# Stick-breaking attention: the order of score and mask matmuls of two heads

## The diff under test

Each unit issued score, score, mask, mask (head 0, head 1, head 0, head 1). Now it issues score and mask of head 0, then score and mask of head 1. The operands, shapes and banks are the same, and so are the waits and the one semaphore increment, behind the last mask.

```diff
                 m, w = u % 2, width(u)
                 for j in range(2):
                     half = slice(j * 64, j * 64 + 64)
-                    pe.matmul(c.bank[2 * m + j][:, 0:w], c.qt[half, u // 2, m * P:m * P + P],
-                              c.kt[half, u // 2, 0:w], start=True, stop=False)
-                for j in range(2):
-                    mm = pe.matmul(c.bank[2 * m + j][:, w - P:w], c.ident[:, :], c.unseen[:, :],
-                                   start=False, stop=True)
+                    bank = c.bank[2 * m + j]
+                    pe.matmul(bank[:, 0:w], c.qt[half, u // 2, m * P:m * P + P], c.kt[half, u // 2, 0:w],
+                              start=True, stop=False)
+                    mm = pe.matmul(bank[:, w - P:w], c.ident[:, :], c.unseen[:, :], start=False, stop=True)
                 mm.then_inc(scored, 1)
```

## The computation

```python
for blk in range(S // Q_BLOCK):
    q0 = blk * Q_BLOCK
    end = q0 + Q_BLOCK
    qb = q[:, :, q0:end]; kb = k[:, :, :end]; vb = v[:, :, :end]
    z = jnp.einsum('bhqd,bhkd->bhqk', qb, kb) * scale
    mask = (kpos[None, :] < qpos[:, None])[None, None]
    log_beta = jax.nn.log_sigmoid(z)
    log_one_minus = jnp.where(mask, log_beta - z, 0.0)
    later = lax.cumsum(log_one_minus, axis=3, reverse=True) - log_one_minus
    w = jnp.where(mask, jnp.exp(log_beta + later), 0.0)
    outs.append(jnp.einsum('bhqk,bhkd->bhqd', w, vb))
```

## Where the time went without the edit

| | |
|---|---|
| time, median of 3 runs | 2004.86 us (2003.14 to 2007.22) |
| profiled execution, its own time | 2004.86 us |
| its span | 2003.0 us, 24014 instructions |
| TensorE matmul, busy | 1804.1 us (90%) |
| TensorE weight load, busy | 1116.3 us (56%) |
| VectorE, busy | 774.6 us (39%) |
| ScalarE, busy | 485.7 us (24%) |
| DMA, mean rate | 299 GB/s |

### Its profile

One profiled execution on the slowest core, in us unless ns is written; L12 is line 12 of the kernel. 1 busy time (PEld: TensorE's weight loads), 2 busy tenths in 40 slices (PEclk: granted clock), 3 DMA queues, 4 the chain that ended last, 5 costly groups with the idle time before them and its releaser, 6 DMA issues. The chain is left out here.

```text
span 2003.0 us, 24014 instructions
## 1 busy us (share of the span) xinstructions
PE 1804.1 (90%) x9847; PEld 1116.3 (56%) x9848; DVE 774.6 (39%) x1038; ACT 485.7 (24%) x567; POOL 68.3 (3%) x89
## 2 busy tenths in 40 slices
PE   5989678999999998989988996898799989988998
PEld 5963554333333333333333332877699977667887
DVE  5537553112222112212211211647654557455554
ACT  3314411000001000011000000523434443335442
POOL 6300000000000000000000000100000000000000
PEclk9999888999999999999999999998899999989999
DMA  8549687999999999999999995744364544773551
GB/s 293 195 127 350 238 328 317 424 427 426 428 427 427 428 428 428 427 427 428 427 428 428 428 426 221 255 140 160 126 210 168 169 169 137 261 242 134 200 187 59
DMA packets 133571, 598.28 MB, mean 299 GB/s; under 512 B 16865, under 2 KB 17009, under 8 KB 108769
## 3 DMA queue, kind: packets, MB, share of 16 engines
q1 hardware_dynamic: 120384, 588.27, 74.2%
q10 hardware_dynamic: 12288, 6.45, 1.2%
q0 software_dynamic: 800, 2.11, 0.3%
HBM read 595.70 MB, written 1.11 MB: 298 GB/s over the span
## 5 line engine op out<-in xcount | busy, mean ns | idle before, releaser
L175 DVE TENSOR_TENSOR wl<-raw,wh 128x2048 fp32r<-128x2048 f32 x126 | 288.0, 2322 | 89.7 <-ACT wh L169 89.3
L169 ACT ACTIVATE wh<-raw 128x2048 fp32r<-128x2048 f32 x126 | 236.7, 1911 | 200.6 <-PE banks L203 115.6
L219 PE MATMUL banks<-xth,wh 128*128 128x256 f32 x800 | 224.8, 281 | 9.3 <-DVE xtl L280 6.4
L219 PE MATMUL banks<-xth,wl 128*128 128x256 f32 x800 | 224.9, 281 | 0.0
L219 PE MATMUL banks<-xtl,wh 128*128 128x256 f32 x800 | 224.5, 281 | 0.0
L1267 DVE COPY hid<-banks 128x512 f32<-128x512 f32 x32 | 22.1, 692 | 519.4 <-PE banks L1218 519.4
L1218 PE MATMUL banks<-moe_halves,xs 128*64 128x512 f32 x816 | 187.6, 605 | 9.5 <-DMA moe_halves<-in_w_exp_in 9.5
L219 PEld LDWEIGHTS banks<-xth,wh 128*128 128x128 f32 x800 | 150.9, 189 | 10.5 <-DVE xtl L280 6.8
L219 PEld LDWEIGHTS banks<-xtl,wh 128*128 128x128 f32 x800 | 151.5, 189 | 0.3
L219 PEld LDWEIGHTS banks<-xth,wl 128*128 128x128 f32 x800 | 151.1, 189 | 0.0
L203 PE MATMUL banks<-wh,xth 128*128 128x512 f32 x336 | 136.2, 405 | 10.7 <-PEq L599 5.5
(11 more groups left out here) (378 smaller groups left out, 2212.4 us busy)
## 6 DMA issues: line engine op xcount, KB each, us to landing
moe_halves<-in_w_exp_in SPq DMA_DIRECT2D x51, 2048.0 KB, 40.8
raw<-in_mlp_w SPq DMA_DIRECT2D x64, 1024.0 KB, 5.7
moe_left<-in_w_exp_in SPq DMA_DIRECT2D x26, 2048.0 KB, 34.7
moe_halves<-in_w_exp_out SPq DMA_DIRECT2D x25, 2048.0 KB, 44.4
raw<-in_w_exp_in SPq DMA_DIRECT2D x25, 2048.0 KB, 40.8
raw<-in_ada_w SPq DMA_DIRECT2D x48, 1024.0 KB, 6.4
moe_left<-in_w_exp_out SPq DMA_DIRECT2D x14, 2048.0 KB, 43.9
moe_gates<-in_w_exp_in SPq DMA_DIRECT2D x13, 2048.0 KB, 37.9
```

The costliest lines, as they stand in the source:

```text
L169: act.activation(c.wh[:, slot], c.raw[:, slot], ACT.Copy).then_inc(c.high_ready, 1)
L175: dve.tensor_tensor(c.wl[:, slot], c.raw[:, slot], c.wh[:, slot].bitcast(F32), ALU.subtract).then_inc(c.low_ready, 1)
L219: mm = pe.matmul(out, w[:, slot, k, cols], x[:, k0 + k, :], start=first and k == 0 and j == 0 and b % 2 == 0, stop=last and k == CK - 1 an ...
```

## Forecast, written ahead of the run

The prediction took TensorE to pace the stage. Added costs of 0.84 us per wide and 0.63 per narrow unit, 8 of each, made 11.8 us; less 0.4 us hidden, it forecast 2016.3 us, range 2010 to 2019.5.

## On the chip

New time over old: 1.0106, so slower.

The new order took 2023.95 us, the median of 4 runs (2019.25 to 2034.94), against 2004.0 us (2001.67 to 2007.22): a ratio of 1.0106, 95% interval 1.0057 to 1.0155. It is slower, and by more than forecast. The times of the new order also lie 16 us apart, those of before 6 us. The trace of the kernel after is of one more execution, which took 2026.69 us; its parts add up to that time, not to the median.

The account below looks back on a forecast made before the run.

Parts of the forecast that it names:

- TensorE paces the stage: Attention stage, 1713 to 1763 us: TensorE busy 12.00 of 12.00 us, no wait for DMA, ScalarE or VectorE between.
- The rival, that DMA sets the pace: Same stage: modulation-weight arrivals set the pace, added work fills waits, time stays about 2005 us; chance of same 0.06.
- Lost overlap and added switches: Each unit: scores stream separately, 0.42 us wide or 0.21 narrow, plus two switches of about 0.21; 11.8 us in all.
- 0.4 us that waits at the first units would hide: First units of the stage: TensorE waits for others anyway, which hides a little added work; 0.4 us taken off.
- the clock was taken as fixed: Attention stage: TensorE's granted clock read as 1.00, that is 2.4 GHz, with no term for a fall.

Follow-up runs that it names:

- the second: The new order in all units, unchanged, timed again against the kernel before: 2035.09 us, median of 4, ratio 1.0132.

## Review

### Why the prediction was right about the order and wrong about the time

The change made the kernel 20 us slower in the first group of times. 11.4 us of that is the order's own price: a 128-row mask matmul now stands between the 64-row score matmuls of the two heads, so they no longer overlap, and TensorE changes between the two shapes twice more per unit. The rest came with a fall of TensorE's granted clock to half speed at the opening of the stage, which the new order brings about.

- **TensorE paces the stage: right.** The prediction read that from a fully busy TensorE with no wait for another engine. With the order of before and three more mask matmuls in each of the 16 units (two trace records of 0.107 us for each, 10.3 us in all) the kernel took 10.7 us more. The rival, that DMA sets the pace (its share was 1.00) and would hide the added work, falls by this.
- **Lost overlap and added switches: right in kind and nearly in size.** The prediction took 0.42 or 0.21 us per unit for two heads' scores that no longer stream together, and 2 x 0.21 us for changing between 64-row and 128-row matmuls, 1.47 us per wide and narrow unit together. At the full clock the kernel after shows 8.04 us per two units against 6.62 before: 1.42 us, 11.4 us for the 16. The prediction came to the same 11.4 by 11.8 less 0.4 us that waits at the first units would hide; nothing was hidden there, as the 1.10 us of idle before the first scores is there before and after. With the new order kept and each mask cut to its head's own 64 rows, the heads overlapped again in spite of the alternation and the kernel took 1996.27 us beside 2002.99 (half of each mask is left out there). The cause is the 128-row matmul between the heads. The Trainium skill, "TensorEngine Tiling (Array Packing)", section "Tiling Modes", says that a change of tiling mode drains TensorE. The traces agree: four mask records took 0.65 us to the next step and ten took 1.31, which leaves an estimate of 0.2 us for the change of shape, and no such gap stands inside a unit of 64-row matmuls.
- **The step that failed: the clock was taken as fixed.** The prediction read 1.00 from the trace of before and let it stand, with nothing in the sum or the range for a fall. The new order at the opening of the stage brought the clock to 0.50 (1.2 GHz) for 30.7 us in the first trace after and for 47.8 us in another. In the first, of an execution of 2026.69 us, the stage grew by 25.1 us, 11.4 of them at the full clock's price and 13.7 with the low clock. The median, 2023.95 us, lies 20 us above the 2004.0 of before; less the 11.4 that leaves some 8.6 us for the clock, by difference and not from a trace. At a full clock it would have been about 2015.4 us, near the forecast of 2016.3 and inside its range.
- **Where the clock is lost: at the opening.** TensorE sits idle for 1.10 us right before the first scores, with either order. With the old order behind it the clock stayed at 1.00; with the new one it fell 1.5 to 2.6 us after the first scores, in all three traces with that opening. With the new order in the first 4 of 16 units alone the kernel lost 14.0 us, where the full clock's price is 2.8, with 20.4 us at half speed in its trace. With it in the other 12 alone it lost 8.1 us, against a price of 8.5, and the clock never fell in its trace. It did not fall either with five masks per unit in the old order (1.00 at the opening, 10.7 us more), nor with the new order and 64-row masks (1.00, 6.7 us less), so neither a longer stage nor the alternation of the heads alone is enough. The two losses add up to 22.1 us, near the 20 of the first group of times but not near the 32.1 of the second, in which the clock stayed low for longer.
- **The new order also seems to keep it low.** When TensorE idled 4.56 us in place of 1.10, the order of before lost the clock too, but had it back after 6.8 us, 5 us after its first scores; the time was 2010.2 us. With only the first 4 units in the new order the clock came back 3.6 us after the old order did. Each of these rests on one trace. With the new order throughout it stayed low for 30.7 or 47.8 us, in stretches in which TensorE was recorded busy 10.00 of 10.00 us. The Trainium skill, "TensorE: Matmul & The Clock Gate", section "What's actually happening", ties the gate to how busy TensorE has been recently. In these traces the busy column cannot stand for that: it was full at a clock of 0.50.
- **What stays open.** Why the clock comes back after 30.7 us in one run and 47.8 in another with the same program, and whether it is the array's thinner use or the gaps at the changes that matter, no run told apart. Nor did a run open the stage in the new order without the 1.10 us of idle before it. The spread of the times (2016.68 to 2036.67 us in one group) suggests that some executions lose little clock. The mean granted clock of the whole program points the same way in that group, 0.962 for the execution of 2016.68 us and 0.953 to 0.955 for the other three; that would be some 30 to 40 us less at half speed, an estimate from these means and the spans. It does not say where in the program, and the execution with 30.7 us of low clock in this stage also had 0.962.

### What to carry to other kernels

Keep matmuls of different row halves next to each other, and count changes between 64-row and 128-row shapes: here each cost an estimated 0.2 us beside the overlap lost. Where TensorE paces a stage that opens behind an idle gap, a sparser opening may cost more through the clock than by its own instructions (14.0 us in all, of which 2.8 us are the order's own price), so give the range room upward and look at the clock at either side of the stage first. Masks that can be confined to a head's own rows are worth a look, since a form with that shape ran 6.7 us faster than the kernel before; but it leaves out half of each mask, and no run here has a complete mask in that shape.

### What the runs showed of the hardware

- A 128-row matmul between two 64-row matmuls of different halves ends their overlap; a 64-row matmul at the same place does not (new order, masks cut to 64 rows), and both heads' scores then still ran together though issued with a mask between them (0.66 us for a narrow unit's eight matmul records, against 1.07 us before with 128-row masks side by side).
- TensorE stayed at 1.2 GHz for 30.7 and 47.8 us in two traces of the new order while its matmul records filled the whole time, which I had not expected of an engine without idle time. With the order of before it came back from 1.2 GHz 5 us after the first scores.
